# Trunk kernel with a mixture of experts: rows gathered in float32, halves made out of PSUM

### Which function is being tuned?

```python
def moe_swiglu(h, router, w_gate, w_up, w_down):
    t = h.reshape(B * S, D)
    logits = (t @ router).astype(jnp.float32)
    top_v, top_i = lax.top_k(logits, TOP_K)
    w = jax.nn.softmax(top_v, axis=-1)
    combine = jnp.sum(jax.nn.one_hot(top_i, N_EXPERTS, dtype=jnp.float32) * w[..., None], axis=1)
    out = jnp.zeros_like(t)
    for e in range(N_EXPERTS):
        out = out + combine[:, e:e + 1].astype(t.dtype) * swiglu(t, w_gate[e], w_up[e], w_down[e])
    return out.reshape(B, S, D)
```

### Which lines change?

`hn` is kept in float32 only; the two halves `hn_hi` and `hn_lo`, and the ACT and DVE instructions that made them, are gone, and the tiles of that stage no longer share space with it. A gather is 16 products of `hn` and `S` as plain float32, in one block, where there were two blocks of 16 with a down unit between them. ACT still copies the result to the high half; the low half is a subtraction on DVE, PSUM less the high half, placed in DVE's queue between the last conversions of a group. The first unit of the first group runs its products with the high half ahead of those with the low half. The exponential of the expert weights stands ahead of the first gather's copy in ACT's queue. (Semaphore declarations are left out of the diff.)

```diff
@@ -247,14 +247,9 @@
             V = sb("V", [P, TT, D], where=a3)
             pT = sb("pT", [P, 2, 4, P], where=a3)
         with ExitStack() as a4:
-            with ExitStack() as h4:
-                hn = sb("hn", [P, TT, D], where=h4)
-            with ExitStack() as t4:
-                aT_hi = sb("aT_hi", [P, 2, 2 * UK, P], F32R, where=t4)
-                aT_lo = sb("aT_lo", [P, 2, 2 * UK, P], F32R, where=t4)
-            sb("aT_home", [P, 4 * D], where=a4)
-            hn_hi = sb("hn_hi", [P, TT, D], F32R, where=a4)
-            hn_lo = sb("hn_lo", [P, TT, D], F32R, where=a4)
+            aT_hi = sb("aT_hi", [P, 2, 2 * UK, P], F32R, where=a4)
+            aT_lo = sb("aT_lo", [P, 2, 2 * UK, P], F32R, where=a4)
+            hn = sb("hn", [P, TT, D], where=a4)
             with ExitStack() as g4:
                 gb = sb("gb", [P, D], where=g4)
             gt = sb("gt", [P, 2 * CW], where=a4)
@@ -286,6 +281,12 @@
         y_lo = (hTf_lo[:, D:2 * D], yl_lo[:])
         gl_lo = gl_r[HD:P]
 
+        def gathered_bank(group):
+            return 2 if group is FIRST_H else 8 - 2 * group.jobs
+
+        def pair_view():
+            return ps[:, 4:8].rearrange("p b n -> p (b n)").rearrange("p (k c) -> p k c", c=2 * P)
+
         O_BANKS = (4, 5, 6, 7)
         X_BANKS = (1, 4)
 
@@ -747,31 +748,18 @@
             transposed_hi(3, RIGHT)
             stream_squares(3, 1)
             hi_to(N_MOE + 2)
-            for t in range(TT):
-                act.wait_ge(hn_done, t + 1)
-                nc.scalar.activation(hn_hi[:, t], hn[:, t], ACT.Copy).then_inc(hn_hi_done, 1)
 
             def both(bank, n=2 * CW):
                 return ps[:, bank:bank + 2].rearrange("p b n -> p (b n)")[:, 0:n]
 
-            def pair_view():
-                return ps[:, 4:8].rearrange("p b n -> p (b n)").rearrange("p (k c) -> p k c", c=2 * P)
-
             def gathered_hi(group):
-                act.wait_ge(m_gat, group.nth(1, 2))
+                act.wait_ge(m_gat, group.nth(1))
                 if group.jobs == 1:
-                    nc.scalar.activation(xg_hi[:].rearrange("p k s -> p (k s)"), both(4), ACT.Copy).then_inc(m_xh, 1)
+                    nc.scalar.activation(xg_hi[:].rearrange("p k s -> p (k s)"), both(gathered_bank(group)), ACT.Copy
+                                         ).then_inc(m_xh, 1)
                 else:
                     nc.scalar.activation(xg_hi[:], pair_view()[:, :, 0:P], ACT.Copy)
                     nc.scalar.activation(xl[:, :, 0:HD], pair_view()[:, :, P:P + HD], ACT.Copy).then_inc(m_xh, 1)
-
-            def gathered_lo(group):
-                act.wait_ge(m_gat, group.nth(2, 2))
-                if group.jobs == 1:
-                    nc.scalar.activation(xg_lo[:].rearrange("p k s -> p (k s)"), both(6), ACT.Copy).then_inc(m_xl, 1)
-                else:
-                    nc.scalar.activation(xg_lo[:], pair_view()[:, :, 0:P], ACT.Copy)
-                    nc.scalar.activation(xl[:, :, HD:P], pair_view()[:, :, P:P + HD], ACT.Copy).then_inc(m_xl, 1)
 
             def y_to_hi(job, done, weighed):
                 act.wait_ge(used, done)
@@ -826,7 +814,6 @@
                 hi_to(group.jobs * FFN_UNITS - 1, group)
                 nxt[0] = 0
                 hi_to(1, following)
-                gathered_lo(following)
 
             def single(group, following, converted):
                 nxt[0] = converted
@@ -884,10 +871,9 @@
                 else:
                     gathered(group, following)
 
-            gathered_hi(FIRST_H)
-            gathered_lo(FIRST_H)
             act.wait_ge(w_diff, 1)
             nc.scalar.activation(tv[:, 3], tv[:, 2], ACT.Exp).then_inc(w_exp, 1)
+            gathered_hi(FIRST_H)
             single(FIRST_H, SECOND_H, LR)
             single(SECOND_H, Group("HL", PAIRS_M, 2), 2)
             act.wait_ge(blocks, 1)
@@ -1299,16 +1285,16 @@
                skip_group_check=True).then_inc(slotted, 1)
             keep_busy(9)
 
-            def gather(group, part):
+            def gather(group):
 
                 pe.wait_ge(m_S, group.nth(1))
-                h, wide = (hn_hi, hn_lo)[part], group.jobs * P
+                wide = group.jobs * P
                 per = CW // wide
                 for k in range(KT):
-                    bank = 4 + k // per + (2 * part if group.jobs == 1 else 0)
                     for t in range(TT):
-                        ins = mm(ps[:, bank, k % per * wide:(k % per + 1) * wide], h[:, t, k * P:(k + 1) * P],
-                                 S[:, t, 0:wide], start=k % per == 0 and t == 0, stop=t == 1, skip_group_check=True)
+                        ins = mm(ps[:, gathered_bank(group) + k // per, k % per * wide:(k % per + 1) * wide], hn[:, t, k * P:(k + 1) * P],
+                                 S[:, t, 0:wide].bitcast(F32), start=k % per == 0 and t == 0, stop=t == 1,
+                                 skip_group_check=True)
                 ins.then_inc(m_gat, 1)
 
             def scatter(jobs, j):
@@ -1369,6 +1355,24 @@
                         mm(ps[:, h], hi, wlo[:, ls, cols], start=False, stop=False)
                         ins = mm(ps[:, h], lo, whi[:, hs, cols], start=False, stop=k == UK // 2 - 1)
                     ins.then_inc((left_done, used)[h], 1)
+
+            def opening_unit(group):
+
+                tiles, width = UK * CW // PAIR_W[0], PAIR_W[0]
+                hs, ls = group.m0 % HR, group.m0 % LR
+                pe.wait_ge(lo_done, group.units(0))
+                pe.wait_ge(m_xh, group.nth(1))
+                for k in range(tiles):
+                    for h in range(width // CW):
+                        cols = slice(k * width + h * CW, k * width + (h + 1) * CW)
+                        mm(ps[:, 4 + h], xg_hi[:, k], whi[:, hs, cols], start=k == 0, stop=False)
+                        mm(ps[:, 4 + h], xg_hi[:, k], wlo[:, ls, cols], start=False, stop=False)
+                pe.wait_ge(m_xl, group.nth(1))
+                for k in range(tiles):
+                    for h in range(width // CW):
+                        cols = slice(k * width + h * CW, k * width + (h + 1) * CW)
+                        ins = mm(ps[:, 4 + h], xg_lo[:, k], whi[:, hs, cols], start=False, stop=False)
+                ins.then_inc(used, 1)
 
             def heavy_unit(group, i, src, bank, first, last, middle):
 
@@ -1420,13 +1424,17 @@
                     light_unit(group, i, lambda k: aTl[:, p % 2, 2 * n + k], 2, *edge, middle)
 
             def single(group, following):
-                pe.wait_ge(m_xh, group.nth(1))
-                pe.wait_ge(m_xl, group.nth(1))
+                if group is not FIRST_H:
+                    pe.wait_ge(m_xh, group.nth(1))
+                    pe.wait_ge(m_xl, group.nth(1))
                 for p in range(PAIRS):
                     if p:
                         pe.wait_ge(m_silu, group.nth(p, PAIRS))
                     for n in range(PAIR_U[p]):
-                        half_unit(group, "G", 0, p, n)
+                        if group is FIRST_H and p == 0 and n == 0:
+                            opening_unit(group)
+                        else:
+                            half_unit(group, "G", 0, p, n)
                         if p == 1 and n == 1:
                             act_transposes(group, 0)
                     if p == 0 and group is SECOND_H:
@@ -1451,14 +1459,10 @@
                             if n == 1:
                                 act_transposes(group, p)
                             if p == PAIRS - 1 and n == 2:
-                                gather(following, 0)
+                                gather(following)
                 pe.wait_ge(m_tlo, group.nth(PAIRS, PAIRS))
                 for n in range(PAIR_U[PAIRS - 1]):
                     down_unit(group, 0, PAIRS - 1, n)
-                    if n == 0:
-                        if following.jobs == 2:
-                            pe.wait_ge(m_xh, following.nth(1))
-                        gather(following, 1)
 
             def pair(group, following):
                 pe.wait_ge(m_xh, group.nth(1))
@@ -1512,22 +1516,17 @@
                 pe.wait_ge(l_tlo, group.light(PAIRS, PAIRS))
                 pe.wait_ge(m_tlo, group.nth(PAIRS, PAIRS))
                 if following is not None:
-                    gather(following, 0)
+                    gather(following)
                 down_unit(group, 1, PAIRS - 1, 0)
                 down_unit(group, 0, PAIRS - 1, 0)
-                if following is not None:
-                    pe.wait_ge(m_xh, following.nth(1))
-                    gather(following, 1)
                 down_unit(group, 1, PAIRS - 1, 1)
                 if following is not None:
                     down_unit(group, 0, PAIRS - 1, 1)
                 else:
                     last_unit(group, PAIRS - 1, 1)
 
-            pe.wait_ge(hn_hi_done, 2)
-            gather(FIRST_H, 0)
-            pe.wait_ge(hn_lo_done, 2)
-            gather(FIRST_H, 1)
+            pe.wait_ge(hn_done, 2)
```

(32 more changed lines are left out.)

### What did one profiled run look like?

One profiled execution on the slowest core, in us unless ns is written; L12 is line 12 of the kernel. 1 busy time (PEld: TensorE's weight loads), 2 busy tenths in 40 slices (PEclk: granted clock), 3 DMA queues, 4 the chain that ended last, 5 costly groups with the idle time before them and its releaser, 6 DMA issues.

```text
span 1424.1 us, 17408 instructions
## 1 busy us (share of the span) xinstructions
PE 1394.5 (98%) x6581; PEld 1144.5 (80%) x6581; DVE 1123.6 (79%) x806; ACT 981.8 (69%) x773; POOL 31.4 (2%) x37
## 2 busy tenths in 40 slices
PE   7999999999999999999999999999999999999998
PEld 7978888888888888888887877777887778787776
DVE  6975445455733678889888999999999999999997
ACT  5854344344565467777768788879788888788885
POOL 2000000001300000000000000000000000000000
PEclk9999999999999979999999999999999999999999
DMA  9556565565532549989999999999999999999995
GB/s 336 169 180 207 186 198 178 179 194 170 166 119 83 198 161 371 373 301 325 378 384 340 366 406 410 402 402 408 378 396 409 405 399 408 403 378 409 409 395 233
DMA packets 142225, 434.86 MB, mean 305 GB/s; under 512 B 6960, under 2 KB 9120, under 8 KB 142144
## 3 DMA queue, kind: packets, MB, share of 16 engines
q1 hardware_dynamic: 141680, 433.11, 81.6%
q0 software_dynamic: 368, 0.63, 0.2%
q10 hardware_dynamic: 96, 0.03, 0.0%
HBM read 432.69 MB, written 1.05 MB: 305 GB/s over the span
## 4 chain that ended last, share of the span: by engine, by line
PE 70%; DVE 11%; DMA 10%; ACT 5%; issue 4%; DVEq 0%; SPq 0%; POOL 0%; ACTq 0%
PE ps L1384 9%; PE ps L1386 9%; PE ps L1385 9%; PE ps L916 8%; PE ps L918 8%; PE ps L917 8%; DVE wlo L1574 8%; DMA raw<-in_moe_w_down_dram 5%; DMA raw<-in_moe_w_up_dram 5%; PE ps L1399 4%; PE ps L1400 4%; ACT whi L518 3%; PE ps L1310 2%; PE ps L1319 1%; PE ps L1146 1%
## 5 line engine op out<-in xcount | busy, mean ns | idle before, releaser
L1574 DVE TENSOR_TENSOR wlo<-raw,whi 128x2048 fp32r<-128x2048 f32 x407 | 917.2, 2285 | 123.4 <-PE ps L918 73.1
L518 ACT ACTIVATE whi<-raw 128x2048 fp32r<-128x2048 f32 x407 | 775.8, 1917 | 211.0 <-PE ps L918 83.3
L1384 PE MATMUL ps<-whi,hT_hi 128*128 128x512 f32 x560 | 222.9, 398 | 9.3 <-DVE wlo L1574 7.7
L1385 PE MATMUL ps<-wlo,hT_hi 128*128 128x512 f32 x560 | 219.0, 391 | 0.0
L1386 PE MATMUL ps<-whi,hT_lo 128*128 128x512 f32 x560 | 218.9, 391 | 0.0
L916 PE MATMUL ps<-whi,hT_hi 128*128 128x512 f32 x384 | 153.2, 399 | 2.4 <-DVE wlo L1574 1.4
L918 PE MATMUL ps<-whi,hT_lo 128*128 128x512 f32 x384 | 149.7, 390 | 0.0
L917 PE MATMUL ps<-wlo,hT_hi 128*128 128x512 f32 x384 | 149.5, 389 | 0.0
L1384 PEld LDWEIGHTS ps<-whi,hT_hi 128*128 128x128 f32 x560 | 105.6, 189 | 42.2 <-DVE wlo L1574 15.4
L1399 PE MATMUL ps<-whi,xl 128*128 128x512 f32 x336 | 131.8, 392 | 0.7 <-DVE wlo L1574 0.7
L1400 PE MATMUL ps<-wlo,xl 128*128 128x512 f32 x336 | 130.9, 390 | 0.0
(11 more groups left out here) (337 smaller groups left out, 1568.6 us busy)
## 6 DMA issues: line engine op xcount, KB each, us to landing
raw<-in_moe_w_gate_dram SPq DMA_DIRECT2D x112, 1024.0 KB, 8.8
raw<-in_moe_w_down_dram SPq DMA_DIRECT2D x112, 1024.0 KB, 9.6
raw<-in_moe_w_up_dram SPq DMA_DIRECT2D x110, 1024.0 KB, 8.9
raw<-in_fox_w_in_dram SPq DMA_DIRECT2D x16, 1024.0 KB, 5.3
raw<-in_ffn_w_gate_dram SPq DMA_DIRECT2D x14, 1024.0 KB, 5.1
raw<-in_ffn_w_up_dram SPq DMA_DIRECT2D x14, 1024.0 KB, 5.1
raw<-in_ffn_w_down_dram SPq DMA_DIRECT2D x14, 1024.0 KB, 5.1
raw<-in_lru_w_in_dram SPq DMA_DIRECT2D x8, 1024.0 KB, 11.6
```

What stands on the lines that cost most here:

```text
L518: nc.scalar.activation(whi[:, m % HR], src, ACT.Copy).then_inc(hi_done, 1)
L1384: mm(ps[:, bank + h], hi, whi[:, hs, cols], start=first and k == 0, stop=False)
L1385: mm(ps[:, bank + h], hi, wlo[:, ls, cols], start=False, stop=False)
L1574: nc.vector.tensor_tensor(wlo[:, m % LR], src, whi[:, m % HR].bitcast(F32), ALU.subtract).then_inc(lo_done, 1)
```

### How fast was the old version?

| what | value |
|---|---|
| median of 3 runs | 1418.67 us (1417.80 to 1419.18) |
| profiled execution | span 1424.1 us |
| PE busy | 1394.5 us (98%) |
| DVE busy | 1123.6 us (79%) |
| ACT busy | 981.8 us (69%) |
| DMA, mean over the span | 305 GB/s; 378 to 410 GB/s in most of the last 16 slices of 40 |
| chain that ended last | PE 70%, DVE 11%, DMA 10%, ACT 5%, issue 4% |

### Did it help?

Slower: a run takes 0.75% more time than it did.

| | before | after |
|---|---|---|
| median of 4 runs | 1418.40 us (1417.80 to 1419.18) | 1429.32 us (1428.92 to 1429.96) |
| profiled execution, span | 1424.1 us | 1428.4 us |
| ratio of the times | | 1.0075, 95% interval 1.0063 to 1.0086 |

The kernel became 10.9 us slower. A second profile of the unchanged kernel, taken with the experiments, has a mean clock of 1.000 and a span of 1416.1 us.

A forecast was written before the change was run, and what follows sets the result against it. It took PE to set the pace at the first pair gather (+3 us) and loads at 400 GB/s at the two inside the pair loop (+0.7 us each): 1418.7 + 4.4 = 1423 us, range 1417.5 to 1430.

The forecast's parts named there:

- The price of a product: Pair gathers on PE: 0.45 us per 256-wide float32 product, 7.2 us for 16 against 4.1 us, so +3.1 us three times.
- Single gathers free: The two 128-wide gathers: 3.6 us for 16 float32 products, about what two rounded halves of 1.9 us take; no cost.
- Nothing gained at the start: First gather to first expert product: same end, ACT's only copy still ahead, earlier exponential not on PE's path; gain about 0.
- The half clock: First gather, before the change: it runs at half clock, its second half taking 3.62 us against 1.90 us later.
- The first pair's gather, +3 us: Pair gather at the end of the second single expert: PE sets the pace, DVE's unit conversions wait; +3 us.
- The two inside the pair loop, +0.7 us each: Other two pair gathers: loads at 400 GB/s, six raw slots cover most of a 7 us pause; +0.7 us each.
- The sum: Whole kernel: 1418.7 + 4.4 = 1423 us, with a chance of 0.58 for slower.
- DVE's new place in the order: Pair gathers: unit conversions on DVE wait behind gather, ACT copies and subtractions; DVE, 94% busy, catches up slowly.

### Why the direction was right and the size too small

**The main cause.** The kernel became slower, 1418.4 to 1429.3 us (ratio 1.0075, interval 1.0063 to 1.0086), because a pair's gather by plain float32 products takes PE 6.7 us where the two rounded halves took 3.8 us, and the three of them stand where PE has next to no idle time (it waits 0.2 us in the 33 us from a pair's gather to the next scatter) and the loads, once set back, do not catch up. With the float32 products replaced by as many rounded products as before, all else changed, the kernel took 1419.97 us (ratio 1.0006, interval 0.9994 to 1.0018). With nothing but 3.4 us of idle rounded products put in front of each pair's gather in the old kernel, it took 1428.83 us. The price of the products themselves is 3 x 2.9 = 8.7 us of the 10.9; the other 2 us or so come with the one block and the subtraction or are noise, and the runs do not say which.

**The price of a product: right.** The prediction read 0.45 us for a 256-wide float32 product from another line of the kernel and forecast 7.2 us for a pair's gather, 3.1 us more than before. The trace shows 7.07 us in the profile's record and 6.7 us by starts, 2.9 us more. The Trainium skill, page "FP8 and Floating Point Precision", section "TensorE Precision Notes", says that a true float32 product makes four passes through the array. The trace agrees roughly at 256 columns: 6.71 us for 16 products against 1.91 us for 16 rounded ones, 3.5 times. At 128 columns it does not show in the time: 3.75 us against 2.00 us, 1.9 times.

**Single gathers free: right.** At 128 columns it estimated 3.6 us for 16 float32 products, like the two rounded halves. The trace has 3.75 us, against 2.00 + 2.00 us, and the first pair's gather, which follows both single groups, starts at 738.31 us before and 738.00 us after.

**Nothing gained at the start: right.** It said that the gather and one ACT copy would still stand ahead of the first expert product, and that the earlier exponential was not on PE's path. At full clock that product starts at 504.53 us before and 504.34 us after. The half clock that the prediction saw there is not in every execution: the second profile of the old kernel does not have it, and of 13 timed runs one shows its mean clock (0.992) and a time of 1425.41 us.

**The first pair's gather, +3 us: nearly right.** It put it where PE sets the pace. From that gather to the first scatter behind it the trace shows 32.19 us before and 36.33 us after, 4.1 us more.

**The two inside the pair loop, +0.7 us each: the step that failed.** It argued that loads at 400 GB/s set the pace there and that six landed units cover most of a pause of 7 us. Each costs 3.7 us in the trace. The mean over the pair stage hid two parts. Behind a gather PE sets the pace: it waits 0.2 us in the 33 us to the next scatter, and for the 47 us behind that the conversions on ACT wait for PE and not for loads. Landed units lie in the load slots (`raw`) there, so the loads drop below their 409 GB/s, to 349 GB/s between 60 and 80 us behind the gather, already in the old kernel. More PE time holds the loads up longer (366 instead of 409 GB/s in the first 33 us, 3.9 us of loading lost over 80 us). Later in the pair ACT waits for loads, which run at 409 GB/s in both kernels, so what was lost is not made up; scatter to the next gather takes 187.7 and 187.9 us. With 3.4 us of idle products in the middle of each pair, where ACT waits for loads, the old kernel lost 3.9 us for the three instead of 9.9 us. Even that is not nothing, because PE waits only about 4 us in a whole pair of 220 us: the idle products took 1.8 us of these waits, and most of the rest was lost. The pair stage has two limits close together, and the prediction counted one.

**The sum.** 4.4 us was forecast and 10.9 us measured; the direction and the range (1417.5 to 1430 us) held, the range by 0.7 us at its upper edge, which is owed to its width and not to the sum. Of the 6.5 us between, 6.0 us are the two terms of 0.7 us that were 3.7 us each; the first pair's term was 1.1 us too small. (The profiled stretches add up to 11.6 us, a little more than the medians differ.)

**DVE's new place in the order: blamed for too much.** The prediction let the conversions wait behind the subtraction. DVE does idle 4.4 us in front of it and works 1.9 us on it, yet with the low half of the pairs back on ACT the kernel still took 1428.93 us, and with rounded products in place of the float32 ones, the subtraction left where it is, 1419.97 us. With the float32 gather cut into two blocks and a down unit of each job between them, it took 1427.47 us, which the intervals (1.0050 to 1.0083 against 1.0063 to 1.0086) do not tell from the change. What is left of the cut stays open; it is at most 2 us.

**The busy share.** The Trainium skill, page "Trainium Kernel Development and Optimization", section "Performance Expectations", warns that the busy time of matmuls tells badly how close to its limit a kernel is. The trace agrees in so far as PE's records overlap: a gather's record of 7.07 us is followed by the next product after 6.71 us. The share misled here as an average too: PE is 98% busy before and after, and the same 3.4 us of products cost 3.3 us a piece in one place and 1.3 us in another. PE's waits, stretch by stretch, told the two places apart.

### What carries over to other kernels?

A stage whose loads run at their ceiling on average does not absorb work everywhere: where landed units already wait in their slots, added time of the engine that they wait for stops the loads, and loads that run at their ceiling afterwards leave no way to catch up. Read, in short stretches behind the point where the work is added, the load rate and what the consumers wait for, and add work where they wait for loads. Add up the waits of the engine that gets the work as well: here they were about 4 us a pair, spread over it, and 3.4 us of products in one place used up 1.8 us of them. Before taking float32 products for a pair of rounded halves, price them at the width in use: at 128 columns they were even here, at 256 they cost 2.9 us for 16.

### What did the runs show of the hardware?

- A rounded product of 128 columns costs as much as one of 256: 16 of them take 1.90 to 2.00 us at 128 columns and 1.91 us by starts (2.08 us in the record) at 256. That is why the plain float32 gather was free at 128 columns, where half the width halves its price (3.75 us against 7.07 us for 16), and not at 256.
- One profiled execution of the unchanged kernel ran PE at the lower of its two levels (1.2 of 2.4 GHz; granted clock 0.52 from 493 to 514 us) about the first gather, 3.62 us for 16 products that take 2.00 us at 2.4 GHz, and its span was 8.0 us above that of the other (1424.1 and 1416.1 us). One of 13 timed runs of that kernel has the same mean clock, 0.992, and took 1425.41 us, where the others took 1416.59 to 1419.93 us. A span of one execution can hide most of a difference of 10.9 us.
